# Sample states of a gated recurrence: bf16 copies by casting DMA instead of VectorE casts

### What does this kernel compute?

```python
# per sample and head; S is the state read from state_hgrn
o     = A @ v + (q * exp(b)) @ S
S_new = exp(bC)[..., None] * S + (k * exp(bC - b)).T @ v
```

### What was edited?

VectorE's step L is dropped. GpSimd's step L now first issues a transfer that reads the state from DRAM a second time and casts it to bf16 on the way into `S0b`; it waits until TensorE's step X two before has freed the buffer. Step L moves from two dense steps ahead of X to three. TensorE's X waits for that transfer where it waited for the cast; VectorE's X now waits for the float32 load itself.

```diff
-            after(s0 + s - 2, "L", hb, q)
+            after(s0 + s - 3, "L", hb, q)
             after(s0 + s, "X", hb, q)
...
+    S0b_in = [S("S0b_in%d" % i) for i in range(2)]
...
             elif kind == "X":
                 hb, q = s[1], s[2]
                 nq = NSEQ * hb + q
-                e.wait_ge(L_dve, nq + 1)
+                e.wait_ge(S0b_in[q % 2], 16 * (8 * hb + q // 2 + 1))
...
-            elif kind == "L":
-                hb, q = s[1], s[2]
-                nq = NSEQ * hb + q
-                e.wait_ge(S0f_in[q % 4], 16 * (4 * hb + q // 4 + 1))
-                if nq >= 2:
-                    e.wait_ge(X_pe, nq - 1)
-                e.tensor_copy(out=S0b[q % 2], in_=S0f[q % 4]).then_inc(L_dve, 1)
             elif kind == "X":
                 hb, q = s[1], s[2]
                 nq = NSEQ * hb + q
                 e.wait_ge(X_pe, nq + 1)
-                e.wait_ge(L_dve, nq + 1)
+                e.wait_ge(S0f_in[q % 4], 16 * (4 * hb + q // 4 + 1))
...
                 if nq >= 2:
                     e.wait_ge(X_pe, nq - 1)
+                else:
+
+                    e.wait_ge(pu_pe, 8)
+                e.dma_start(out=S0b[q % 2], in_=shg_d[q, 4 * hb:4 * hb + 4].rearrange("h k v -> k h v")).then_inc(S0b_in[q % 2], 16)
                 e.tensor_scalar(out=vmk[q % 2], in0=vN[hb][:, 8, :], scalar1=consts[:, K_SEL + q:K_SEL + q + 1], scalar2=None, op0=ALU.mult).then_inc(L_pool, 1)
```

### What does the profiler show before the change?

The page is one execution under the profiler, slowest core; times in us unless marked ns, Lnnn a source line. Parts: engine busy times, 40 slices in busy tenths (PEclk is TensorE's granted clock), DMA queues, the critical chain, the costliest instruction groups (busy, mean ns, idle before and its releaser), DMA issues.

```text
span 1664.7 us, 29734 instructions; the slowest of 8 cores (1642.0 to 1664.7 us)
## 1 busy us (share of the span) xinstructions
PE 1562.4 (94%) x10436; PEld 916.8 (55%) x10436; DVE 640.6 (38%) x1120; ACT 537.1 (32%) x1115; POOL 223.2 (13%) x315
## 2 busy tenths in 40 slices
PE   2989899989997979999999999999999999999997
PEld 1544544555554556765455566666666666665443
DVE  2864433486552136546523342222222222222153
ACT  2745543473442234454323331111111111111122
POOL 1000000245343001111111001010010101111000
PEclk9999999999999989999999999999999999999999
DMA  9824141457878848888997334443434444546862
GB/s 224 264 54 77 26 64 26 92 120 159 149 144 173 145 113 134 140 146 155 166 167 115 62 73 91 68 72 62 76 58 76 61 73 67 86 72 111 178 228 101
DMA packets 94012, 186.09 MB, mean 112 GB/s; under 512 B 12304, under 2 KB 56592, under 8 KB 89104
## 3 DMA queue, kind: packets, MB, share of 16 engines
q0 software_dynamic: 39248, 116.41, 44.3%
q1 hardware_dynamic: 54624, 67.79, 13.6%
HBM read 274.67 MB, written 22.54 MB: 179 GB/s over the span
## 4 chain that ended last, share of the span: by engine, by line
PE 80%; DMA 9%; DVE 4%; ACT 3%; issue 3%; SPq 1%; POOL 0%; DVEq 0%; ACTq 0%; POOLq 0%
PE dps L627 75%; DMA hgrn_s<-S0f 3%; DMA wu<-wt 2%; DMA wu<-w_outt 2%; PE tp L655 1%; DMA S0f<-shgrn 1%; DVE fb L1227 1%; DMA xt<-x 1%; DMA conv_p<-ufp_t 0%; SPq L1622 0%; PE aav L627 0%; PE asc L627 0%; PE sav L627 0%; PE ssc L782 0%; DVE bP L1257 0%
## 5 line engine op out<-in xcount | busy, mean ns | idle before, releaser
L627 PE MATMUL dps<-hT,wu 128*128 128x384 bf16 (+2 forms) x5376 | 934.1, 330 | 10.5 <-DVE qT L1253 5.9
L627 PEld LDWEIGHTS dps<-hT,wu 128*128 128x128 bf16 x5376 | 517.8, 98 | 365.9 <-issue 28.5
L1114 ACT ACTIVATE gt<-dps,cols 128x384 f32<-128x384 f32 x144 | 83.6, 580 | 464.5 <-PE dps L627 464.5
L1537 POOL DMA_DIRECT2D wu<-wt x132 | 71.7, 545 | 910.4 <-PE dps L627 844.1
L1464 DVE SCALAR_TENSOR_TENSOR tt<-gt,dps 128x384 f32<-128x384 f32 x96 | 53.3, 555 | 261.8 <-PE dps L627 261.8
L627 PE MATMUL dps<-wu,merged 128*128 128x512 bf16 x576 | 125.1, 379 | 3.5 <-DMA wu<-w_outt 2.2
L627 PEld LDWEIGHTS dps<-wu,merged 128*128 128x128 bf16 x576 | 56.1, 98 | 72.3 <-issue 5.3
L1462 DVE SCALAR_TENSOR_TENSOR acc<-gt,dps 128x384 f32<-128x384 f32 x48 | 26.6, 555 | 145.7 <-PE dps L627 145.7
L627 PE MATMUL dps<-wu,hT 128*128 128x512 bf16 x288 | 67.4, 389 | 11.5 <-DVE hT L1207 11.5
L627 PE MATMUL dps<-aconv,wu 128*128 128x384 bf16 x384 | 70.3, 326 | 0.0
L627 PE MATMUL dps<-ob,wu 128*128 128x384 bf16 x384 | 70.3, 326 | 0.0
(11 more groups left out here) (197 smaller groups left out, 1543.3 us busy)
## 6 DMA issues: line engine op xcount, KB each, us to landing
wu<-wt POOLq DMA_DIRECT2D x132, 512.0 KB, 6.6
wu<-w_proj POOLq DMA_DIRECT2D x48, 256.0 KB, 6.5
xt<-x SPq DMA_DIRECT2D x9, 1024.0 KB, 11.1
xr<-x SPq DMA_DIRECT2D x9, 1024.0 KB, 10.2
xt<-xprev SPq DMA_DIRECT2D x8, 1024.0 KB, 6.4
S0f<-shgrn SPq DMA_DIRECT2D x32, 256.0 KB, 3.5
hgrn_s<-S0f SPq DMA_DIRECT2D x32, 256.0 KB, 4.3
wu<-w_kv POOLq DMA_DIRECT2D x16, 512.0 KB, 7.8
```

Source lines behind the costliest of these rows:

```text
L627: ins = e.matmul(out=out, lhsT=l, rhs=r, start=(i == 0), stop=(i == n - 1))
L1114: e.activation(out=gt[n % 2], in_=dps[bank_of[d_no[s]]][:, 0:384], func=AF.Tanh, scale=0.5, bias=cols[:, C_BGATE + i * 16 + f:C_BGATE + i ...
L1537: e.dma_start(out=view, in_=src).then_inc(sem, 16)
```

### How fast was the old version?

| | |
|---|---|
| time, median of 3 runs | 1664.63 us (1658.27 to 1913.31) |
| the profiled execution | 1666.43 us, its slowest core's span 1664.7 us |
| spans of the eight cores | 1642.0 to 1664.7 us |
| TensorE busy, whole span | 1562.4 us (94%) |
| VectorE, ScalarE, GpSimd busy | 640.6, 537.1, 223.2 us |
| the 32 steps X, first to last | 304.6 to 529.8 us |
| 385 to 425 us | TensorE busy 37.31 of 40.00, DMA share 0.94 |
| 425 to 470 us | TensorE busy 40.65 of 45.00, DMA share 0.77 |
| 500 to 535 us | TensorE busy 27.24 of 35.00, DMA share 0.91 |

### What happened to the run time?

Change in run time: +0.91%.

The changed kernel takes 1675.34 us (median of 5 runs, 1674.66 to 1680.78) against 1661.08 us before (median of 5); the ratio is 1.0091, 95% interval [1.0069, 1.0114]. So it is about 15 us slower. One of the five runs before was in a slower state of the chip (1913.31 us) and does not enter the ratio. The spans of all cores but one grew: their mean is 1665.9 us in the profiled execution (1657.3 to 1673.7), 1654.0 us before.

What follows compares the result with a forecast made beforehand. The prediction took TensorE to bound the kernel where the change acts. Its terms, 4 + 1 - 2, gave about 3 us gained and 1662 us, between 1648 and 1678 us in 8 of 10 cases.

Steps and rivals of the forecast that it cites:

- 4 + 1 - 2: Forecast sum: 4 us from the wait for VectorE's cast, 1 us from chained casts, 2 us lost to transfers; about 3 gained.
- What bounds: TensorE bounds the kernel where the change acts; from 290 to 545 us it idles only in scraps.
- The gain, 4 + 1 us: Perhaps 4 us of TensorE's wait for VectorE's cast goes, plus about 1 us from casts in a chain through VectorE.
- most of 5.5 us: Step X's output matmul waited 5.5 us for VectorE's cast; most of it goes, perhaps 4 us.
- three casts of a chain: Around 335 to 360 us some three casts lie in a chain through VectorE; removing them gains about 1 us.
- the wait for GpSimd's masked `v`: TensorE already waits 2.5 us for `vmk`; 32 added issues go ahead of it in GpSimd's queue.
- I take 2 us back for that: Stores, loads and weights get slower in the stretch and copies land later than a float32 load; 2 us lost.
- 30 us of all 16 engines: DMA time of 32 further reads of 512 packets, 0.93 us each, leaving out what casting costs.
- Each copy lands later than 3.5 us.: With DMA engines at nine tenths in parts of the stretch, each copy lands later than a float32 load's 3.5 us.
- The strongest way to the other side: Copies queue behind weight loads or GpSimd falls behind; half of 32 steps could wait 2 us each, ending near 1694 us.
- A loss of over 2%: Whole kernel slower by over 2%: chance 0.05, against 0.92 for within 2% and 0.03 for faster by over 2%.

### Why was the prediction wrong?

The main cause: the 32 new transfers, which fetch each state again as bf16 copies, cost about 26 us, some half by landing after TensorE needed them and half by slowing other work in the stretch, against 11 us that the rest of the change gains. Without the transfers (the bf16 buffers stay zero) the kernel took 1651.19 us, ratio to before 0.9934 [0.9916, 0.9953]; with them, but into buffers that nobody reads, 1666.2 us, 1.0014 [0.9997, 1.0032]; with TensorE waiting for them, 1675.34 us, 1.0091 [1.0069, 1.0114]. Each ratio is to the old kernel run beside it, and by the intervals each half of the 26 us is 13 us give or take 5.

The forecast's sum was 4 + 1 - 2, a gain of 3 us; the runs make it 11 - 26, a loss of 15 us. The measured time lies inside the stated 1648 to 1678 us, but that is the width of the range and no merit of the account.

1. **What bounds.** That TensorE bounds the stretch and that its waits are the currency was right: from 290 to 560 us its waits rose from 24.3 to 33.8 us (mean over the cores), and the spans by 11.9 us.

2. **The gain, 4 + 1 us.** The forecast took most of 5.5 us in which TensorE's output matmul waited for VectorE's cast, and three casts of a chain. The mechanism was right, the size too small: 11 us. In the run without transfers the wait for the cast was gone (4.5 us, mean over the cores before), as forecast. What the forecast missed: the wait for GpSimd's masked `v`, 2.3 us before, which it feared would grow, was gone too, there and in the changed kernel, with that step placed one dense step earlier. All of TensorE's waits in the stretch fell from 24.3 to 16.0 us, the mean span by 10.9 us; some 2.6 us of the gain stand in no wait, and their cause stays open. The late float32 loads do meet VectorE two steps later, for 9.4 us instead of 24.3, and TensorE's wait for that addition rose only from 2.0 to 2.6 us.

3. **The step that failed: "I take 2 us back for that".** Everything that the transfers cost was put into this term, and it measured 26 us. The forecast priced the DMA time well: 30 us of all 16 engines against 34 us measured. But it turned 30 us of extra load, in a stretch where the engines already stood at nine tenths in parts, into 2 us without any path. The path was in the trace before: the float32 load waits for the store of four steps before, a ring of transfers that made a fifth of the chain in this stretch (22.3% of 290 to 545 us went to the state stores), so a transfer that gets slower delays the next. With the copies put into the kernel without transfers, and unread, VectorE's wait for the float32 loads rose from 9.4 to 30.7 us (mean over the cores), and TensorE's wait for the addition behind them from 2.6 to 7.3 us. The old kernel with the copies added and unread took 1671.29 us, 1.0061 [1.0038, 1.0084], and the same wait of VectorE rose from 24.3 to 36.8 us.

4. **"Each copy lands later than 3.5 us."** It does, in 7.6 us in the slowest core and up to 19.5 us there, but the forecast gave this no wait of TensorE. What was not asked is when a copy is issued. It needs a buffer that TensorE's step two before has freed, and its place in GpSimd's list is behind VectorE's addition and GpSimd's scaling of that earlier sample, and in the longest wait behind four weight loads. The slot "three dense steps ahead" is only the place in the list; the events set the time. TensorE waited 16.9 to 27.1 us for copies on every core. With four buffers and an issue up to seven steps ahead the same copies, landing as late, cost at most 3.2 us of waiting, and the kernel took 1668.36 us, 1.0033 [1.0009, 1.0056]. With plain transfers of half the bytes read on another queue they landed in 4.8 us and TensorE still waited 10.7 to 17.5 us (1673.19 us, 1.006 [1.0043, 1.0076]). So lead is what this half lacked; how much the queue shared with the weights adds is not parted from the cast and the bytes.

5. **The strongest way to the other side** was the real one in kind: copies queue behind weight loads, GpSimd is late. The size was close and the weight on it too small: 16 steps of 2 us, 32 us, were feared; 10 steps with 26.5 us came in the slowest core, and part of that was covered by other waits that it hides and by the 11 us gained. A loss of over 2% was given a chance of 0.05, and the range ended at 1678 us, so that a loss of 1% stood near its edge, though nothing that the forecast had read excluded it.

What stays open: which part of the 13 us of traffic and issuing is the DMA engines and which is GpSimd. Slower landings of loads and stores point to the DMA engines; no run parts the two.

### What carries over to other kernels?

A cast moved into a DMA is not free when the stretch is already full of transfers: price the new transfers by what waits for the transfers that they slow, here a load-after-store ring, and not by a share of the engines' time. For the lead of a prefetch count from the event that lets it be issued (buffer free, the queue's earlier work done) to its need, and compare that with its landing time in this stretch; a slot number in a program list is no lead. And a version with the transfer left out, beside one with the transfer unread, separates gain, traffic and waiting in two runs.

### What did the runs show of the hardware that was not expected?

Packet count mattered less than expected. A copy of 128 packets landed in 6.1 us (mean of the cores' medians) against 6.5 us for 512. From 296 to 545 us, with equal numbers of weight loads, the software queue's share was 51.3% with 32 copies of 128 packets, 55.0% with 512 and 41.3% without copies: (0.513 - 0.413) x 249 = 25 us of all 16 engines against 34 us. The issue on GpSimd fell from 0.82 to 0.60 us.

The Trainium skill, "DMA: Bandwidth & Descriptors", section "Issuing engines are not separate DMA queues", says that spreading transfers over issuing engines saves only issue time. Here a transfer of the same size in SBUF and as many packets landed in 4.8 us (median) from SyncE's queue and in 7.6 us from GpSimd's, where weight loads stand ahead of it. The cast was left out and half the bytes were read, so the causes are not parted; that the choice of the queue matters to a landing is not shown by this pair. The longest wait points that way: a copy issued behind four weight loads landed in 19.48 us, SyncE's loads in the same 33 us in 4.6 us (median).

With one wait of 9.79 us the granted clock was 0.71 over 25 us from the middle of the wait on, and the dense step behind it took 5.32 us in place of 2.76 us: this wait of TensorE cost more than its own length.
